# Moving the weight blocks' low parts to VectorE, and multiplying the level queries in place

## The diff under test

The queries of a level are multiplied by their decays in place, in the tile of the level, and not into a tile with zeros in which the two heads of a pair stand on a diagonal. So levels 0 to 5 now take, as level 6 did, one matmul of 64 rows and 64 columns per head instead of one of 128 rows and 128 columns per pair of heads. The products of levels 4 and 5 move from VectorE's part after the first level matmuls to its part ahead of them. Head order in the attention tile changes with that. The low parts of the weight blocks are made by VectorE: the first ahead of everything, the next two ahead of the first job, then after each dense step up to two blocks ahead of it.

```diff
                     pe.wait_ge(hc_kk, 3 * g + 2)
-                    pe.wait_ge(hc_kq, 3 * g + 2)
+                    pe.wait_ge(hc_kq, 2 * g + 2)
                 if s == 1:
                     pe.wait_ge(hc_kk, 3 * g + 3)
-                    pe.wait_ge(hc_kq, 3 * g + 3)
                     pe.wait_ge(hc_lv, 8 * g + 5)
...
-                            if l < 6:
-                                out = pm[:, bank + j, :].rearrange("p (h s) -> p h s", h=2)[:, :, at:at + 64]
-                                last = pe.matmul(out, el[:, j, :], q_diag[:, l % 4, j], start=True, stop=True)
-                                continue
                             for hh in range(2):
                                 r = slice(64 * hh, 64 * hh + 64)
-                                last = pe.matmul(pm[:, bank + hh, j * 256 + at:j * 256 + at + 64], el[r, j, :],
-                                                 el[r, j, half:], start=True, stop=True)
+                                last = pe.matmul(pm[:, bank + hh, j * 256 + at:j * 256 + at + 64], el[r, j, :], odd[r, j],
+                                                 start=True, stop=True)
...
         @block.gpsimd
         def _(pool):
-            made = [0]
-
-            def split_lo(upto):
-
-                while made[0] < min(upto, len(W_ROW)):
-                    j = made[0]
-                    pool.wait_ge(hi_made, j + 1)
-                    pool.tensor_tensor(w_lo[:, j % RAW_BUFS, :], w_raw[:, j % RAW_BUFS, :],
-                                       w_hi[:, j % HI_BUFS, :].bitcast(F32), ALU.subtract).then_inc(lo_made, 1)
-                    made[0] += 1
-
-            def dense(x):
-                split_lo(JOBS[x][-1] + 3)
...
-            split_lo(2)
...
         @block.vector
...
+            made = [0]
+
+            def split_lo(upto):
+
+                while made[0] < min(upto, len(W_ROW)):
+                    j = made[0]
+                    dve.wait_ge(hi_made, j + 1)
+                    dve.tensor_tensor(w_lo[:, j % RAW_BUFS, :], w_raw[:, j % RAW_BUFS, :],
+                                       w_hi[:, j % HI_BUFS, :].bitcast(F32), ALU.subtract).then_inc(lo_made, 1)
+                    made[0] += 1
...
                 if n == 2:
-                    link(dve.memset(q_diag, 0.0))
...
-            def diagonal(lev, qs):
-                for hh in range(2):
-                    r = slice(64 * hh, 64 * hh + 64)
-                    last = tt(q_diag[r, lev % 4, :, hh, :].rearrange("p j (n b) -> p j n b", b=1 << lev),
-                              halves(level(lev)[r], lev)[1], halves(qs[r], lev)[1], ALU.mult)
-                return last
...
-                    for lev in ((0, 1), (2, 3))[g - 1]:
-                        last = diagonal(lev, qs)
+                    for lev in GROUPS[g - 1]:
+                        e1 = halves(level(lev), lev)[1]
+                        last = tt(e1, e1, halves(qs, lev)[1], ALU.mult)
                     last.then_inc(hc_kq, 1)
...
                 if s == 0:
                     dve.wait_ge(hc_lt, 2 * g + 1)
-                    diagonal(4, qs)
-                    diagonal(5, qs).then_inc(hc_kq, 1)
                     copied(c, g, range(4))
...
             dve.wait_ge(par_ld, 16)
+            split_lo(1)
             for x, part in STEPS:
+                if x == ('job', 0, 'gates'):
+                    split_lo(3)
                 if x[0] in steps[part]:
                     steps[part][x[0]](x)
+                if part == 'dense':
+                    split_lo(JOBS[x][-1] + 3)
```

More of the change, by code:

```diff
@@ L405, in build @@
         early = flat(6, 2)[:, 0:8 * CH].rearrange("p (n t) -> p n t", n=8)
-        q_diag = flat(15, 2)[:, 0:8 * CH].rearrange("p (l j h t) -> p l j h t", l=4, j=2, h=2)
         den_w = flat(15)[:, 0:2 * CH].rearrange("p (j t) -> p j t", j=2)
@@ L880, in hP @@
                         bank, at = LEV_AT[l]
-                        el, half = level(l), 1 << l
+                        el, odd = level(l), halves(level(l), l)[1]
                         for j in range(2):
-                            if l < 6:
-                                out = pm[:, bank + j, :].rearrange("p (h s) -> p h s", h=2)[:, :, at:at + 64]
-                                last = pe.matmul(out, el[:, j, :], q_diag[:, l % 4, j], start=True, stop=True)
-                                continue
                             for hh in range(2):
                                 r = slice(64 * hh, 64 * hh + 64)
-                                last = pe.matmul(pm[:, bank + hh, j * 256 + at:j * 256 + at + 64], el[r, j, :],
-                                                 el[r, j, half:], start=True, stop=True)
+                                last = pe.matmul(pm[:, bank + hh, j * 256 + at:j * 256 + at + 64], el[r, j, :], odd[r, j],
+                                                 start=True, stop=True)
                     last.then_inc(hc_lt, 1)
@@ L908, in hP @@
                             last = pe.matmul(pm[64 * hh:64 * hh + 64, 2, j * CH:(j + 1) * CH], vc[:, c, v0:v0 + 64],
-                                             att[:, 2 * j + hh, :], start=False, stop=(hh == 1), skip_group_check=True)
+                                             att[:, 2 * hh + j, :], start=False, stop=(hh == 1), skip_group_check=True)
                     last.then_inc(hc_ot, 1)
@@ L1617, in _ @@
             steps = {
-                'dense': dict(job=dense, ahead=dense, wout=dense, up=dense, down=dense, ple=dense),
+                'dense': {},
                 'aux': dict(sq=squares, resid=residual, pload=pload, ys=ysplit),
                 'pre': dict(hdiag=hdiag, hE=hE, mc=mc), 'pe': {}, 'post': {}}
-            split_lo(2)
             for x, part in STEPS:
@@ L2020, in hQ @@
                 dve.wait_ge(sm_c, q + 1)
-                tt(att.rearrange("p (j h) t -> p j h t", j=2), same[:, :, c, :].unsqueeze(3).to_broadcast([P, 2, 2, CH]),
+                tt(att.rearrange("p (h j) t -> p j h t", j=2), same[:, :, c, :].unsqueeze(3).to_broadcast([P, 2, 2, CH]),
                    ident.unsqueeze(1).unsqueeze(1).to_broadcast([P, 2, 2, CH]), ALU.mult).then_inc(hc_lv, 1)
@@ L2055, in copied @@
                     bank, col = LEV_AT[lev]
+                    dat = pm[:, bank:bank + 2, :].rearrange("p h (j s) -> p (h j) s", j=2)[:, :, col:col + 64]
                     if lev == 6:
-                        out = att.rearrange("p (j h) t -> p j h t", j=2)[:, :, :, half:]
-                        dat = pm[:, 0:2, :].rearrange("p h (j s) -> p j h s", j=2)[:, :, :, 0:half]
-                        mk = mk.unsqueeze(1).unsqueeze(1).to_broadcast([P, 2, 2, half])
+                        out = att[:, :, half:]
+                        mk = mk.unsqueeze(1).to_broadcast([P, 4, half])
                     else:
-                        dat = pm[:, bank:bank + 2, :].rearrange("p a (h s) -> p (a h) s", h=2)[:, :, col:col + 64]
                         dat, mk = dat.rearrange("p i (n b) -> p i n b", b=half), mk.unsqueeze(1).to_broadcast([P, 4, n, half])
```

## The program it belongs to

```python
def _layer(h, p_l, lst, w, lb, pos, wbuf, prompt):
    u = _rmsnorm(h, w['norm1_g']) @ w['w_in']
    ...
    h = h + jnp.concatenate([y_a, y_b, y_c, y_d], axis=-1) @ w['w_out']
    f = _rmsnorm(h, w['norm2_g']) @ w['w_up']
    h = h + jnp.square(jax.nn.relu(f)) @ w['w_down']
    h = h + jax.nn.sigmoid(h @ w['w_ple_gate']) * (p_l @ w['w_ple_proj'])
    return h, (h_new, conv_new, k_new, v_new, s_new, c_new, n_new, m_new)

def _hgrn2_chunk(s0, inp):
    q, k, logf, v = inp
    ...
    b = jnp.cumsum(logf.astype(F32), axis=1)
    ...
    diff = b[:, :, None] - b[:, None, :]
    decay = jnp.exp(jnp.where(causal[None, :, :, None, None], diff, NEG_BIG))
    att = jnp.einsum('bthd,bshd,btshd->btsh', qf, kf, decay)
    ...
```

## Where the time went without the edit

| what | us |
|---|---|
| median of 3 runs | 3012.87 (3012.63 to 3017.95) |
| the profiled execution, its own time | 3006.86 |
| its span | 3005.0 |
| TensorE busy | 2848.2 (95%) |
| VectorE busy | 1359.4 (45%) |
| GpSimd busy | 1453.1 (48%) |
| ScalarE busy | 1118.0 (37%) |
| GpSimd's low parts of weights, 428 of them, 2461 ns each | 1051.7 |
| TensorE waited for GpSimd: low parts of weights | 20.1 |
| for its hidden low parts, the product ahead of hdiag, m_lo, y_lo | 9.8, 8.7, 5.9, 3.9 |
| mean granted TensorE clock | 0.974 |

### One profiled run, no edit

One profiled execution on the slowest core, in us unless ns is written; L12 is line 12 of the kernel. 1 busy time (PEld: TensorE's weight loads), 2 busy tenths in 40 slices (PEclk: granted clock), 3 DMA queues, 4 the chain that ended last, 5 costly groups with the idle time before them and its releaser, 6 DMA issues.

```text
span 3005.0 us, 43935 instructions
## 1 busy us (share of the span) xinstructions
PE 2848.2 (95%) x18088; PEld 2510.0 (84%) x18088; DVE 1359.4 (45%) x2323; ACT 1118.0 (37%) x1732; POOL 1453.1 (48%) x912
## 2 busy tenths in 40 slices
PE   7998988899989999999999999999999999999998
PEld 6878766677767798889988887878889779999998
DVE  6637246556725545534442366554652433222222
ACT  5442334452342544343332344443333243322232
POOL 3336333446623744446653564434763365555553
PEclk9999999999989999999999999999999999999999
DMA  4322222332222332222221242322322134223232
GB/s 164 113 78 75 81 64 78 100 110 81 83 87 73 113 126 83 87 71 85 85 78 63 72 148 85 99 72 92 97 79 86 51 97 152 92 92 92 92 92 85
DMA packets 85717, 274.34 MB, mean 91 GB/s; under 512 B 9482, under 2 KB 10762, under 8 KB 85520
## 3 DMA queue, kind: packets, MB, share of 16 engines
q1 hardware_dynamic: 71312, 243.23, 26.0%
q10 hardware_dynamic: 14208, 28.31, 2.7%
HBM read 251.31 MB, written 20.19 MB: 90 GB/s over the span
## 4 chain that ended last, share of the span: by engine, by line
PE 77%; DVE 8%; POOL 4%; ACT 3%; issue 2%; DMA 1%; ACTq 0%; DVEq 0%; POOLq 0%; SPq 0%
PE pj L631 22%; PE pj L633 22%; PE pj L632 22%; DVE sl L1632 2%; PE pm L715 2%; POOL w_lo L1521 2%; PE pm L885 1%; ACT w_hi L1041 1%; POOL m_lo L1605 1%; PE pm L981 1%; PE pm L959 1%; PE pm L989 1%; DMA out_y<-res 1%; DVE wide L2063 1%; DVE sl L2177 0%
## 5 line engine op out<-in xcount | busy, mean ns | idle before, releaser
L1521 POOL TENSOR_TENSOR w_lo<-w_raw,w_hi 128x1024 fp32r<-128x1024 f32 x428 | 1051.7, 2461 | 995.4 <-ACT w_hi L1041 995.2
L631 PE MATMUL pj<-m_hi,w_hi 128*128 128x260 f32 (+1 forms) x2320 | 747.6, 322 | 15.4 <-POOL m_lo L1605 5.9
L633 PE MATMUL pj<-m_hi,w_lo 128*128 128x260 f32 (+1 forms) x2320 | 732.1, 316 | 0.0
L632 PE MATMUL pj<-m_lo,w_hi 128*128 128x260 f32 (+1 forms) x2320 | 731.6, 315 | 0.0
L631 PE MATMUL pj<-hid,w_hi 128*128 128x260 f32 (+1 forms) x1920 | 631.6, 329 | 23.9 <-POOL hid L1598 9.8
L633 PE MATMUL pj<-hid,w_lo 128*128 128x260 f32 (+1 forms) x1920 | 621.2, 324 | 0.0
L1041 ACT ACTIVATE w_hi<-w_raw 128x1024 fp32r<-128x1024 f32 x428 | 447.8, 1051 | 390.3 <-PE pj L633 364.1
L632 PE MATMUL pj<-hid,w_hi 128*128 128x260 f32 (+1 forms) x1536 | 497.1, 324 | 0.0
L631 PEld LDWEIGHTS pj<-m_hi,w_hi 128*128 128x128 f32 x2320 | 441.8, 190 | 54.6 <-POOL w_lo L1521 10.5
L632 PEld LDWEIGHTS pj<-m_lo,w_hi 128*128 128x128 f32 x2320 | 441.3, 190 | 31.4 <-issue 3.6
L633 PEld LDWEIGHTS pj<-m_hi,w_lo 128*128 128x128 f32 x2320 | 441.6, 190 | 28.5
(11 more groups left out here) (305 smaller groups left out, 3316.0 us busy)
## 6 DMA issues: line engine op xcount, KB each, us to landing
w_raw<-in_w SPq DMA_DIRECT2D x428, 512.0 KB, 3.5
out_e<-stage SPq DMA_DIRECT2D x23, 260.0 KB, 3.7
sl<-out_e SPq DMA_DIRECT2D x23, 260.0 KB, 4.1
out_y<-res ACTq DMA_DIRECT2D x16, 260.0 KB, 4.7
out_y<-res ACTq DMA_DIRECT2D x16, 256.0 KB, 4.7
x_b<-in_x SPq DMA_DIRECT2D x4, 520.0 KB, 13.6
res<-in_x ACTq DMA_DIRECT2D x8, 260.0 KB, 4.6
res<-out_y ACTq DMA_DIRECT2D x8, 260.0 KB, 5.2
```

Source lines behind the costliest of these rows:

```text
L631: pe.matmul(out, wh, hi[:, k, c0:c1], start=(k == 0), stop=False)
L632: pe.matmul(out, wh, lo[:, k, c0:c1], start=False, stop=False)
L633: last = pe.matmul(out, wl, hi[:, k, c0:c1], start=False, stop=(k == n - 1))
L1521: pool.tensor_tensor(w_lo[:, j % RAW_BUFS, :], w_raw[:, j % RAW_BUFS, :], w_hi[:, j % HI_BUFS, :].bitcast(F32), ALU.subtract).then_inc(lo_ ...
```

## A guess before measuring

The prediction took TensorE to bound the kernel, busy for 2848 of 3005 us. From 3013 us it took 42 us of gains and added charges of 2 and 10 us: 2983 us, range 2945 to 3015 us.

## Timing with the edit

New time over old: 0.9961, so close to no change.

| | us, median | ratio to before, 95% interval |
|---|---|---|
| before | 3012.87 | |
| changed | 2999.28 (2998.54 to 3002.87, 5 runs) | 0.9961 [0.9945, 0.9978] |

The change makes the kernel 13.6 us faster, 0.4%. The forecast had 30 us.

The account below looks back on a forecast made before the run.

Parts of the forecast that it names:

- the 34 us that relieving GpSimd was to win at two kinds of waits: TensorE's waits for GpSimd: 20 us for low parts of weights plus 14 us, about half of GpSimd's other waits.
- TensorE bounds the kernel, with 157 us of idle time to win: Whole kernel: TensorE is busy 2848 of 3005 us; its 157 us idle and the slower clock behind gaps can be won.
- VectorE stays near 1700 us, the low part takes 1.2 us, and other operations get 150 to 200 us shorter: VectorE: 428 low parts at 1.2 us add 514 us, its other operations lose 150 to 200 us; total near 1700 us.
- The path gains the 20 us that TensorE waited for low parts: TensorE's direct waits for the weight parts GpSimd makes, 20.1 us, were counted as a 20 us gain.
- Half of GpSimd's other waits, 14 us: TensorE's waits for hid, m_lo, y_lo and the product, 28 us together: about half, 14 us, was to be gained.
- About 8 us at the level matmuls, since the products of levels 4 and 5 no longer stand between the two groups: TensorE's 13 us of waits for VectorE's masked copies ahead of the later levels: about 8 us was to be gained.
- The matmuls cost the same: Level matmuls on TensorE: nearly the same cost, at most 5 us more over six levels and 16 chunks; 2 us charged.
- I charge 10 us for blocks in VectorE's order: VectorE: a block waits behind the eviction before it, and chains carry 1.2 us more at each dense job; 10 us charged.

## Afterwards

### Why the prediction was wrong

The main cause of the measured outcome: each part of the change gives most of the gain by itself, and they do not add up. With the level change alone the kernel took 2999.55 us, 12.5 us less than before; with the low parts moved alone 3002.78 us, 9.3 us less; with both 2999.28 us, 13.6 us less. One reason is that both shorten the same waits in the second pass. The other is that VectorE lost elsewhere what it won, where it had to take low parts in its order. With the low parts of 39 of the 428 blocks put back on GpSimd, in the three stretches where the lead was lost, the changed kernel took 2975.3 us: 24.0 us of losses from 9% of the blocks.

The time fell to the forecast's side and into its range, but the sum did not bring it there: the 34 us that relieving GpSimd was to win at two kinds of waits came to 9.3 us with the low parts moved alone, and much of that in other waits. That it lies within 2945 to 3015 us is owed to the width of the range.

- "TensorE bounds the kernel, with 157 us of idle time to win": right. Its busy time stayed at 2847 us and its idle time fell from 156.8 to 149.9 us. With the 39 blocks put back it was idle for 134.4 us and busy for 2842.4 us, at a mean granted clock of 0.976 against 0.974, so a smaller part of that gain is the clock's.
- "VectorE stays near 1700 us, the low part takes 1.2 us, and other operations get 150 to 200 us shorter": the mechanism was right, the sizes partly. A low part took 1.27 us, the rest fell by 298 us (252 us with the low parts moved alone, the level products unchanged), and the total was 1606 us. The prediction had nothing for what the level change takes off VectorE, 65 us with that change alone.
- "The path gains the 20 us that TensorE waited for low parts": this step failed. The total was 19.6 us afterwards. The faster low part did cut old waits by some 9 us: the longest, near 720 us of the run, went from 4.1 to 1.8 us, and 3.3 us after 2510 us went altogether. But some 8 us of new ones came, where VectorE was not yet at the block. On VectorE a block stands behind the eviction of the job two before it: at one place its high part was begun at 1096.2 us, the low part at 1110.5 us, after VectorE had waited 10.8 us for a norm, and TensorE stood 5.3 us. Making the low parts ahead of the evictions took the total to 7.6 us, but then VectorE waited 651 us for high parts and the kernel took 3074.62 us.
- "Half of GpSimd's other waits, 14 us": also failed. The wait for its hidden parts stayed at 9.8 us and the one for the product ahead of hdiag went from 8.7 to 9.7 us; since the relief left them as they were, they did not come from GpSimd's queue. Only m_lo fell, from 5.9 to 3.7 us, and y_lo rose from 3.9 to 4.8 us.
- "About 8 us at the level matmuls, since the products of levels 4 and 5 no longer stand between the two groups": the term was too small, and its reason is only a part of it. The waits for VectorE there fell from 17.8 to 4.1 us, and the level change alone was worth 12.5 us. With the products of levels 4 and 5 put back behind the first matmuls the kernel took 3003.13 us, so that 3.6 of the 12.5 us can be put to their place, with intervals that overlap. In the second pass, where TensorE's waits fell from 14.1 to 5.0 us, they were 10.0 us with the products put back. The rest comes with the other parts of the level change (six products in place of twelve, half-size matmuls) and is not split further.
- "The matmuls cost the same": right. The products of the first four levels took 2.00 us in every chunk, and 1.94 to 2.02 us in 15 of 16 chunks before (3.08 us in the other, while the granted clock was at the lower of its two levels).
- "I charge 10 us for blocks in VectorE's order": mis-sized. The lead fell by 12.6 us in the second pass's attention, by 7.7 us in the first jobs of layer two and by 6.4 us at the third place, 26.7 us in all. With GpSimd making the blocks of these places it fell by 2.7 us there, which leaves 24.0 us for VectorE's order. The charge named the eviction ahead of a block and 1.2 us of work for each. It left out what costs most in the attention, idle time: VectorE waited 3.1 and 3.4 us for a high part in the middle of a softmax whose next operation takes 0.16 us, and the step of one chunk went from 7.6 to 10.8 us.

The sum was 42 us of gains less 12 us of charges. Measured one by one, the level change gave 12.5 us where the sum had 8 less 2, and moving the low parts gave 9.3 us where it had 34 less 10. Together they gave 13.6 us, 8.2 us less than the two added: both shorten the same stretch, where TensorE's waits for VectorE fell from 14.1 us to 5.0, 9.0 and 4.1 us with the levels, the low parts and both.

### What to carry to other kernels

Before work moves to another engine, ask what it waits for there and what stands behind it in that engine's order. An engine that only did this one thing could wait at little cost, as GpSimd did for 995 us, and an engine with chains of small operations cannot. A faster producer cuts the waits in which the producer was at work, and adds others where it is not yet at it; compare the waits place by place, since an equal total (20.1 and 19.6 us here) can hide both. The start of one common operation in two traces, block by block, shows at which places a change wins and loses, and then the losing places alone can be undone.

### What the runs showed of the hardware

In the changed kernel a low part on VectorE took 1217 ns in the median and up to 2366 ns. All 23 that took over 1500 ns overlapped with work of GpSimd, and none of the 366 without such an overlap took over 1227 ns. One of the long ones:

```profile
1700.15 2.58 POOL L1585 TENSOR_TENSOR m_lo<-res,m_hi 128x520 fp32r<-128x520 f32 x2 [3.16 <-ACT m_hi L1430]
1701.64 2.18 DVE L1617 TENSOR_TENSOR w_lo<-w_raw,w_hi 128x1024 fp32r<-128x1024 f32 x1
```

GpSimd's two operations run from 1700.15 to 1702.73 us, and the low part is begun in the midst of them and takes 2.18 us. The step of VectorE that makes the inputs' low parts for the first 512 tokens (128x512, both inputs in SBUF) fell from 1585 to 750 ns in the mean once GpSimd had left the weights. That the relief of a second engine took 252 us off VectorE (with the low parts moved alone), almost a fifth of what it does, was more than expected; the end time of that version fell by 9.3 us.
